# Retention over the prompt: the state carried from tile to tile replaced by direct products with every earlier tile

**Profiler page.** How to read it: one execution, slowest core, us unless ns; L and a number is a source line. 1 busy time by engine, 2 the same in 40 slices (tenths; PEclk the granted TensorE clock), 3 DMA queues, 4 the chain that set the end, 5 groups by cost and what they waited for, 6 DMA issues and landing times.

```text
span 1089.9 us, 12144 instructions
## 1 busy us (share of the span) xinstructions
PE 1018.4 (93%) x4712; PEld 825.0 (76%) x4712; DVE 652.0 (60%) x911; ACT 514.2 (47%) x690; POOL 153.9 (14%) x180
## 2 busy tenths in 40 slices
PE   4999999999999998999997999998399999999995
PEld 3788888787777776788775788777278888888884
DVE  4677775224443343345243745578779898989890
ACT  3523223335444443433352222354568787878771
POOL 1000020111202210211112000012102121212111
PEclk9999999999999999999998999999599999999998
DMA  9143355272615423334669634215899999999993
GB/s 306 44 146 131 126 176 199 89 252 81 208 48 194 139 93 130 116 126 152 235 223 372 247 121 155 95 80 197 336 417 364 384 405 384 405 384 405 384 324 44
DMA packets 62034, 237.59 MB, mean 218 GB/s; under 512 B 5392, under 2 KB 5568, under 8 KB 49648
## 3 DMA queue, kind: packets, MB, share of 16 engines
q1 hardware_dynamic: 41152, 163.32, 39.3%
q0 software_dynamic: 20816, 73.40, 20.2%
HBM read 199.33 MB, written 48.15 MB: 227 GB/s over the span
## 4 chain that ended last, share of the span: by engine, by line
PE 70%; issue 14%; DMA 5%; DVE 4%; ACT 3%; POOL 2%; SPq 0%; POOLq 0%; ACTq 0%; DVEq 0%
PE ps L449 17%; PE ps L451 17%; PE ps L450 17%; PE ps L1657 3%; PE ps L1658 3%; PE ps L1673 2%; DMA q_tok<-z_q 2%; PE ps L1710 2%; PE ps L1633 1%; DMA gate<-z_rg 1%; PE ps L1739 1%; PE ps L1804 1%; PE ps L1820 1%; DMA raw<-in_w_in 1%; DMA z_gr<-stage 1%
## 5 line engine op out<-in xcount | busy, mean ns | idle before, releaser
L449 PE MATMUL ps<-w_hi,s_hi 128*128 128x512 f32 x672 | 268.6, 400 | 11.1 <-DVE od L1421 8.1
L451 PE MATMUL ps<-w_lo,s_hi 128*128 128x512 f32 x672 | 263.5, 392 | 0.0
L450 PE MATMUL ps<-w_hi,s_lo 128*128 128x512 f32 x672 | 263.4, 392 | 0.0
L449 PEld LDWEIGHTS ps<-w_hi,s_hi 128*128 128x128 f32 x672 | 127.6, 190 | 37.9 <-issue 10.1
L451 PEld LDWEIGHTS ps<-w_lo,s_hi 128*128 128x128 f32 x672 | 127.2, 189 | 27.1
L450 PEld LDWEIGHTS ps<-w_hi,s_lo 128*128 128x128 f32 x672 | 127.5, 190 | 24.7
L875 ACT ACTIVATE stage<-ps,x_rstd 128x512 f32<-128x512 f32 x64 | 43.9, 688 | 209.1 <-PE ps L451 209.1
L397 DVE TENSOR_TENSOR w_lo<-raw,w_hi 128x2048 fp32r<-128x2048 f32 x42 | 96.2, 2290 | 51.8 <-ACT w_hi L392 51.6
L392 ACT CAST w_hi<-raw 128x2048 fp32r<-128x2048 f32 x42 | 79.9, 1908 | 13.5 <-DMA raw<-in_w_in 8.2
L451 PE MATMUL ps<-lo_x,x_hi 128*128 128x512 f32 x192 | 75.1, 391 | 0.0
L761 POOL DMA_INDIRECT out_y<-y_exp,s_idx x15 | 43.3, 2885 | 223.3 <-ACT y_exp L1101 223.3
(11 more groups left out here) (289 smaller groups left out, 1778.2 us busy)
## 6 DMA issues: line engine op xcount, KB each, us to landing
raw<-in_w_in SPq DMA_DIRECT2D x32, 1024.0 KB, 7.4
raw_x<-in_w_up SPq DMA_DIRECT2D x30, 1024.0 KB, 12.8
raw_x<-in_w_down SPq DMA_DIRECT2D x18, 1024.0 KB, 12.5
raw<-in_w_gate SPq DMA_DIRECT2D x16, 1024.0 KB, 11.4
raw_x<-in_w_gate SPq DMA_DIRECT2D x16, 1024.0 KB, 12.7
raw<-in_w_down SPq DMA_DIRECT2D x14, 1024.0 KB, 11.5
x_slots<-in_c_empty SPq DMA_DIRECT2D x4, 2112.0 KB, 16.5
x_exp<-x_slots POOLq DMA_DIRECT2D x16, 528.0 KB, 13.0
```

The costliest lines, as they stand in the source:

```text
L449: nc.tensor.matmul(out, s_h, w_h, start=first, stop=False)
L450: nc.tensor.matmul(out, s_l, w_h, start=False, stop=False)
L451: return nc.tensor.matmul(out, s_h, w_l, start=False, stop=last)
```

**Timings so far.**

| what | before |
|---|---|
| median of 3 runs | 1091.71 us (1091.14 to 1093.77) |
| profiled execution, its own time | 1091.71 us |
| span of its trace | 1089.9 us |
| TensorE busy (matmul) | 1018.4 us, 93% |
| VectorE busy | 652.0 us, 60% |
| ScalarE busy | 514.2 us, 47% |
| GpSimd busy | 153.9 us, 14% |
| mean DMA rate | 218 GB/s |
| share of TensorE in the chain of waits | 70% |

**Reference program.**

```python
def retention_chunk(state, q, k, v, log_gamma):
    L = q.shape[2]
    idx = jnp.arange(L, dtype=F32)
    intra = jnp.exp(log_gamma[:, None, None] * jnp.abs(idx[:, None] - idx[None, :]))
    s = jnp.einsum('bhld,bhmd->bhlm', q, k) * intra[None]
    o = jnp.einsum('bhlm,bhmv->bhlv', s, v)
    inter = jnp.exp(log_gamma[:, None] * (idx[None, :] + 1.0))
    o = o + jnp.einsum('bhld,bhdv->bhlv', q, state) * inter[None, :, :, None]
    wk = jnp.exp(log_gamma[:, None] * (L - 1.0 - idx[None, :]))
    new_state = (state * jnp.exp(log_gamma * L)[None, :, None, None]
                 + jnp.einsum('bhld,bhlv->bhdv', k * wk[None, :, :, None], v))
    return new_state, o
...
h = rmsnorm(xp, g_mix[l])                    # 512 prompt frames, state starts at zero
rq, rk, rv, rg, dq, dk, dv, gr, gd = project(h, w_in[l], pos_p, g_q[l], g_k[l])
o_r, s_fin = retention_prompt(rq, rk, rv, log_gamma)
...
h = rmsnorm(xs, g_mix[l])                    # 64 sample frames, state from the cache
s_new, o_r = retention_chunk(state_ret[l].astype(F32), rq, rk, rv, log_gamma)
```

**Patch.** In the prompt part the state is no longer carried from tile to tile. The scores of key tile t are taken against all queries from tile t to the end of the prompt (512, 384, 256 and 128 columns instead of 128 each), multiplied by a decay table that is 512 columns wide, and kept for the whole head. The output of tile t is the sum of t + 1 products, one with each key tile up to t; the product of the queries with the carried state falls away, except for the sample tile. The final state is one accumulated product over the four prompt tiles, issued with the sample's state product at the end of each head, and two VectorE operations a head keep the states, where there were five. The decay table in HBM and its load grow fourfold.

```diff
@@ -81,17 +81,17 @@
     inv = (f(1.0) / (f(10000.0) ** np.linspace(0.0, 1.0, DK // 2, dtype=f))).astype(f)
     ang = (tok.astype(f)[:, :, None] * inv[None, None, :]).astype(f).astype(np.float64)
     rot = np.stack([np.cos(ang), np.sin(ang), np.cos(ang) * SC, np.sin(ang) * SC], axis=1).astype(f)
-    dec = np.zeros((P, H, P))
+    dec = np.zeros((P, H, COLS))
     inter = np.zeros((P, H, P))
     wk = np.zeros((P, TT, H))
-    m, n = p[:, None], p[None, :]
+    m, n = p[:, None], np.arange(COLS)[None, :]
     seen = (m // CHUNK) <= (n // CHUNK)
     for h, g in enumerate(GAMMA):
         apart = np.where((m // CHUNK) == (n // CHUNK), np.abs(n - m), n - m)
         dec[:, h] = np.where(seen, g ** np.where(seen, apart, 0).astype(np.float64), 0.0)
         inter[:, h] = g ** (p[None, :] + 1.0)
         for t in range(PT):
-            wk[:, t, h] = g ** (P - 1.0 - p)
+            wk[:, t, h] = g ** (PROMPT - 1.0 - (t * P + p))
         wk[:SAMPLE, PT, h] = g ** (SAMPLE - 1.0 - p[:SAMPLE])
     ret = np.concatenate([dec.reshape(P, -1), inter.reshape(P, -1), wk.reshape(P, -1)], axis=1).astype(f)
     hide = np.concatenate([np.where(p < CHUNK, NEG, 0.0), np.where(p >= CHUNK, 1.0, 0.0)])[None, :].astype(f)
@@ -192,12 +192,11 @@
     hide = after("hide", [1, 2 * P], bf16)
 
 
-    decay = at("decay", [P, H, P], f32, X + 30720)
+    decay = at("decay", [P, H, COLS], f32, X + 30720)
     inter = after("inter", [P, H, P], f32)
     wk = after("wk", [P, TT, H], f32)
     kw = after("kw", [P, TT, DK], f32)
-    q_int = after("q_int", [P, TT, P], f32)
-    state = after("state", [P, DV], f32)
+    q_int = after("q_int", [P, P], f32)
     assert end[0] <= X + 45056
     rq_tok = at("rq_tok", [P, 2, TT, DK], f32, X + 45056)
     rk_tok = after("rk_tok", [P, 2, TT, DK], f32)
@@ -209,7 +208,8 @@
     st_in = after("st_in", [P, DV], f32)
     st_out = at("st_out", [P, 2, DV], f32, X + 73216)
     ro = at("ro", [P, TT, D_MODEL], f32, X + 77312)
-    sT = at("sT", [P, 2, P], f32, X + 100352)
+    ST_OFF = [0, 512, 896, 1152, 1280]
+    sT = at("sT", [P, 1280 + P], f32, X + 100352)
 
 
     gate_at = [X + 45056, X + 58880, X, X + 30720, X + 98304]
@@ -617,7 +617,7 @@
             dma(st_in[:, :], a["state_ret"][0, 0, h]).then_inc(st_loaded, 16)
 
         def store_states(h):
-            pool.wait_ge(state_evacuated, TT * (h + 1))
+            pool.wait_ge(state_evacuated, 2 * (h + 1))
             dma(o["s_prompt"][h], st_out[:, 0, :]).then_inc(state_stored, 16)
             dma(o["s_sample"][h], st_out[:, 1, :]).then_inc(state_stored, 16)
 
@@ -674,10 +674,10 @@
                     c_ret = a["c_ret"]
                     load_ret_keys(0)
                     load_ret_keys(1)
-                    dma(decay[:, :, :], c_ret[:, 0:H * P].rearrange("p (h c) -> p h c", h=H)).then_inc(ret_in, 16)
-                    dma(inter[:, :, :], c_ret[:, H * P:2 * H * P].rearrange("p (h c) -> p h c", h=H))\
+                    dma(decay[:, :, :], c_ret[:, 0:H * COLS].rearrange("p (h c) -> p h c", h=H)).then_inc(ret_in, 16)
+                    dma(inter[:, :, :], c_ret[:, H * COLS:H * COLS + H * P].rearrange("p (h c) -> p h c", h=H))\
                         .then_inc(ret_in, 16)
-                    dma(wk[:, :, :], c_ret[:, 2 * H * P:].rearrange("p (t h) -> p t h", h=H))\
+                    dma(wk[:, :, :], c_ret[:, H * COLS + H * P:].rearrange("p (t h) -> p t h", h=H))\
                         .then_inc(ret_in, 16)
                 if g == 16:
                     pool.wait_ge(av_ready, 15)
@@ -696,7 +696,7 @@
                     pool.wait_ge(tr_evacuated, small_n["ret", h, 2] + 1)
                     load_ret_keys(h + 2)
                 if t == 0 and h >= 1:
-                    pool.wait_ge(state_evacuated, TT * h)
+                    pool.wait_ge(state_evacuated, 2 * h)
                     load_state(h)
                     if h + 1 < H:
                         load_ret_values(h + 1)
@@ -712,7 +712,7 @@
             dma(z[kind][t * P:(t + 1) * P, c0:c0 + COLS], ring[:, t, :]).then_inc(ring_stored[t], 16)
 
 
-        pool.wait_ge(state_evacuated, UNITS)
+        pool.wait_ge(state_evacuated, 2 * H)
         load_gate("gd", 1, 1)
         for k in range(TT):
             pool.wait_ge(ring_stored[k], 16 * (IN_CHUNKS - PURE))
@@ -1314,23 +1314,14 @@
                 else:
                     ins.then_inc(src_ready, 1)
 
-
-        def keep_state(r):
-            h, t = divmod(r, TT)
-            dve.wait_ge(state_ready, r + 1)
-            if t == 0:
-                ins = v.tensor_copy(state[:, :], ps[:, 4, 0:DV])
-            elif t < PT:
-                dve.wait_ge(state_evacuated, r)
-                if t == PT - 1 and h:
-                    dve.wait_ge(state_stored, 32 * h)
-                out = state[:, :] if t < PT - 1 else st_out[:, 0, :]
-                ins = v.scalar_tensor_tensor(out, state[:, :], GAMMA[h] ** P, ps[:, 4, 0:DV], ALU.mult, ALU.add)
-            else:
-                dve.wait_ge(st_loaded, 16 * (h + 1))
-                ins = v.scalar_tensor_tensor(st_out[:, 1, :], st_in[:, :], GAMMA[h] ** SAMPLE, ps[:, 4, DV:2 * DV],
-                                             ALU.mult, ALU.add)
-            ins.then_inc(state_evacuated, 1)
+        def keep_states(h):
+            if h:
+                dve.wait_ge(state_stored, 32 * h)
+            dve.wait_ge(st_loaded, 16 * (h + 1))
+            dve.wait_ge(state_ready, h + 1)
+            v.tensor_copy(st_out[:, 0, :], ps[:, 4, 0:DV]).then_inc(state_evacuated, 1)
+            v.scalar_tensor_tensor(st_out[:, 1, :], st_in[:, :], GAMMA[h] ** SAMPLE, ps[:, 4, DV:2 * DV],
+                                   ALU.mult, ALU.add).then_inc(state_evacuated, 1)
 
         dve.wait_ge(ret_in, 48)
         for r in range(UNITS):
@@ -1338,16 +1329,15 @@
             c = PURE + H + h
             if t == 0:
                 dve.wait_ge(tr_evacuated, small_n["ret", h, 2] + 1)
-                v.tensor_tensor(q_int[:, 1:TT, :], rqT[:, P:ROWS].rearrange("p (t c) -> p t c", c=P),
-                                inter[:, h, :].unsqueeze(1).to_broadcast([P, PT, P]), ALU.mult).then_inc(qint_ready, 1)
-            rows = P if t < PT else SAMPLE
+                v.tensor_tensor(q_int[:, :], rqT[:, PROMPT:ROWS], inter[:, h, :], ALU.mult).then_inc(qint_ready, 1)
+            rows, width = (P, PROMPT - t * P) if t < PT else (SAMPLE, P)
             dve.wait_ge(s_ready, r + 1)
-            v.tensor_tensor(sT[0:rows, r % 2, :], ps[0:rows, 2 + r % 2, 0:P], decay[0:rows, h, :], ALU.mult)\
-                .then_inc(s_decayed, 1)
-            if t == 0:
+            v.tensor_tensor(sT[0:rows, ST_OFF[t]:ST_OFF[t] + width], ps[0:rows, 2 + r % 2, 0:width],
+                            decay[0:rows, h, 0:width], ALU.mult).then_inc(s_decayed, 1)
+            if t == 1:
                 dve.wait_ge(rqk_in[h % 2], 32 * (h // 2 + 1))
                 if h:
-                    dve.wait_ge(state_ready, TT * h)
+                    dve.wait_ge(state_ready, h)
                 v.tensor_tensor(kw[:, :, :], rk_tok[:, h % 2, :, :], wk[:, :, h:h + 1].to_broadcast([P, TT, DK]),
                                 ALU.mult).then_inc(kw_ready, 1)
             if t in (1, 2):
@@ -1367,7 +1357,8 @@
                 keep_o(UNITS - 1)
             dve.wait_ge(ro_ready, r + 1)
             v.tensor_copy(ro[:, t, h * DV:(h + 1) * DV], ps[:, 7, 0:DV]).then_inc(ro_copied, 1)
-            keep_state(r)
+            if t == PT:
+                keep_states(h)
             if r >= 16:
                 source_lo(1, r - 16)
         source_lo(1, PT)
@@ -1786,8 +1777,8 @@
                 pe.wait_ge(exp_ready, 2 * UNITS)
             else:
                 pe.wait_ge(s_decayed, r - 1)
-            rows = P if t < PT else SAMPLE
-            mm(ps[0:rows, 2 + r % 2, 0:P], rkT[:, t * P:t * P + rows], rqT[:, t * P:(t + 1) * P],
+            rows, width = (P, PROMPT - t * P) if t < PT else (SAMPLE, P)
+            mm(ps[0:rows, 2 + r % 2, 0:width], rkT[:, t * P:t * P + rows], rqT[:, t * P:t * P + width],
                start=True, stop=True).then_inc(s_ready, 1)
 
         def ret_out(r):
@@ -1800,24 +1791,26 @@
                 pe.wait_ge(o_copied, UNITS)
             else:
                 pe.wait_ge(ro_copied, r)
-            out, rows = ps[:, 7, 0:DV], P if t < PT else SAMPLE
-            last = mm(out, sT[0:rows, r % 2, :], rv_tok[0:rows, hb, t, :], start=True, stop=t == 0)
-            if t:
+            out = ps[:, 7, 0:DV]
+            if t < PT:
+                for m in range(t + 1):
+                    at_ = ST_OFF[m] + (t - m) * P
+                    last = mm(out, sT[:, at_:at_ + P], rv_tok[:, hb, m, :], start=m == 0, stop=m == t)
+            else:
                 pe.wait_ge(qint_ready, h + 1)
-                if t < PT:
-                    pe.wait_ge(state_evacuated, r)
-                else:
-                    pe.wait_ge(st_loaded, 16 * (h + 1))
```

(20 more changed lines are left out.)

**Forecast.** TensorE was taken to bound the stage: scores +1.24 and outputs +1.29 us make +2.53 us a head, +10.1 us for four, less 1.7 us hidden, so +8.4 us: 1100.1 us, 8 times in 10 between 1096.8 and 1102.6 us.

**Outcome.** Slower: a run takes 0.79% more time than it did.

| | before | after |
|---|---|---|
| median | 1091.71 us | 1100.56 us |
| ratio to before | | 1.0079 (95% interval 1.0064 to 1.0093) |
| span of the trace | 1089.9 us | 1099.0 us |
| TensorE busy | 1018.4 us | 1030.2 us |
| VectorE busy | 652.0 us | 649.1 us |

What follows compares the result with a forecast made beforehand.

Steps and rivals of the forecast that it cites:

- TensorE bounds the stage: Between about 422 and 568 us TensorE sets the pace, busy 34.21 of 34.50 us, so added work is paid nearly in full.
- The removed chain is worth nothing: In the prompt part, the waits for the carried state that fall away were worth at most a few tenths of a microsecond a head.
- Three output products more a head, 1.29 us: Outputs of each head go from nine products of 256 columns to twelve on TensorE: +1.29 us a head.
- Wider scores, +1.24 us a head: Scores of one head on TensorE go from 1.15 us to 2.39 us: +1.24 us.
- 1.7 us hidden behind the last dense tile: In the last head four state products move behind the last dense tile, where gate store and loads hide their 1.7 us.
- VectorE and the larger table are off the path: Fewer state operations, wider decay products and the larger decay load cost nothing; VectorE is busy 14.98 us of the 34.50 us window.
- the strongest way to end not slower: A DMA drain of some 25 us behind the stage absorbs most of 8.4 us, about 1092 us; within 0.3% 0.05, faster 0.02.

**Why the prediction was right.**

The main cause: retention shares a stage with dense projection tiles in which TensorE is idle for only 0.29 us of a head, and the change gives TensorE more columns to stream in float32: 768 more in the scores and three more output products of 256 in each head. A head grew from 35.37 to 37.97 us, and the kernel from 1091.71 to 1100.56 us.

- **TensorE bounds the stage: right.** Over a whole head it was busy 35.08 of 35.37 us before and 37.68 of 37.97 us after, at full granted clock; the window of 34.50 us that the prediction called one head was a little shorter than one. With six of the ten output products of a head left out of the changed kernel, a head became 2.60 us shorter, which is 6 x 0.43, and the kernel took 1090.01 us: no other engine and no transfer was close enough behind TensorE to take up that time.
- **The removed chain is worth nothing: right.** The prediction gave the waits for the carried state at most a few tenths of a microsecond a head. With TensorE's waits for the state of the unit before taken out of the kernel before, it kept its head of 35.37 us to the hundredth and took 0.9991 of its time (0.9977 to 1.0004). The state of a prompt tile had 24 dense products of 0.23 us, some 5.5 us, to arrive in. The 0.29 us of idle time in a head was a wait for ScalarE's copy of the transposed queries, in both kernels.
- **Three output products more a head, 1.29 us: right.** Six output products fewer made a head 2.60 us shorter, so one is 0.43 us. The Trainium skill, "FP8 and Floating Point Precision", section "TensorE Precision Notes", says that true float32 takes four passes through the array. The traces come near it, if a float32r product takes one pass, which no run here shows: 2.60 us for six times 256 float32 columns is 1.69 ns a column, and a dense float32r product of 512 columns at 0.23 us is 0.45 ns a column, a factor of 3.8.
- **Wider scores, +1.24 us a head: right in kind, a little small.** With the scores cut back to 128 columns a head became 1.31 us shorter: 768 columns at 1.71 ns, nearly the rate of the output products. At 1.69 ns a column the forecast would have had 1.30 us; it took each of the three narrow products that become wider at 0.23 us, where 128 columns at that rate are 0.22 us. The two parts give 2.6 us a head, 10.4 us for four, where the forecast had 10.1.
- **1.7 us hidden behind the last dense tile: borne out by the traces, less clearly by the totals.** With the last head's four state products moved ahead of that tile, its end came 1.73 us and TensorE's resuming behind the gates 1.36 us later, each counted from the first output product of head 1. The total, 1103.53 us or 1.0088 of before, has an interval that overlaps that of the kernel after. The changed kernel with one output product a tile has the head of the kernel before, 35.37 us, with four state products behind the last tile: TensorE resumed 1.64 us earlier than before, and the total was 0.9971 of before (0.9960 to 0.9982). That is shorter beyond the interval, and a little more than the 0.9984 that 1.7 us would give; where the rest comes from was not separated. For the kernel after, 10.4 - 1.7 = 8.7 us agrees with the end of the last dense tile (8.93 us later, 0.18 of them from ahead of the stage).
- **That the total came within 0.5 us of the forecast is partly luck.** TensorE resumed behind the gates 604.85 - 595.21 = 9.64 us later, since the stretch behind the last dense tile was 0.7 us longer in that trace. The spans then differ by 9.1 us and the medians by 8.85 us, and the interval of the ratio runs from 7.0 to 10.2 us.
- **VectorE and the larger table are off the path: right.** With one output product a tile, the wide products of VectorE and the larger table stayed and the head was as long as before, 35.37 us. In the kernel after, VectorE waited 56.1 us in the stage for the output products of TensorE:

```profile
L1359 DVE COPY ro<-ps 128x256 f32<-128x256 f32 x20 | 8.5, 425 | 56.1 <-PE ps L1798 56.1
```

  This row is of the kernel after, groups by line (busy us, mean ns, idle before us and its releaser). The decay table landed 6.9 us after its issue at 377.3 us, against 5.0 us before, and its first use was at 423.0 us.
- **The DMA drain behind the stage did not absorb the delay.** That was named as the strongest way to end not slower. The store at the head of this drain starts when the last dense tile has been folded and staged, so the drain moved with it: from the store of the last gate to TensorE's resuming it took 27.23 us before and 27.94 after, and 27.16 to 27.57 in the other runs. One gate load waits for the last states: it goes out 2.4 us after the store in the three kernels with the prompt-state products behind the last tile, and 0.5 to 0.7 us after it in the other three. The stretches of the first three took 27.94, 27.44 and 27.16 us, those of the others 27.23, 27.57 and 27.56 us, so these traces show no cost of the later load beyond their scatter.

**What to carry to other kernels.**

Breaking a serial chain helps only if someone waits for it: look at the idle time of the engine that bounds the stage, not at the length of the chain. Here each link between prompt tiles had a dense tile of over 5 us to hide in, so trading it for direct products only added columns to a full engine. Where TensorE's stream has next to no gaps, a change can be priced from the starts of its own rows, columns times the rate of the same kind of product, less what moves to a place where TensorE waits anyway.

**What was not expected of the hardware.**

A product costs 0.2 us more where the number of rows it sums over changes between 64 and 128; the product of 128 rows behind one of 64 pays it too. In the kernel before, the three 256-column products of a sample tile (64, 128, 64 rows) took 0.63 us each, against 0.43 us in prompt tiles (chain of waits, start us, us, what):

```profile
458.43 0.63 PE ps L1804 x2
459.06 0.63 PE ps L1811 x2
459.69 0.63 PE ps L1820 x2
```

In the kernel after, four full products follow one another there and cost 1.73 us together, 0.43 us each, while those at a change still take 0.63 us (chain of waits of the kernel after, start us, us, what):

```profile
459.51 0.63 PE ps L1802 x2
460.14 0.63 PE ps L1803 x2
460.77 1.73 PE ps L1812 x8
462.49 0.63 PE ps L1813 x2
```

The Trainium skill, "TensorEngine Tiling (Array Packing)", section "Key Properties", says that changing the tiling mode drains TensorE. These rows agree with a cost at each change, here 0.2 us; no run changed the row counts alone, so that this is the drain is not shown.
